# Index products of the late query block moved into the key projection's last slots, in a hybrid MLA and sparse attention step

**Profiler page.** The page is one execution under the profiler, slowest core; times in us unless marked ns, Lnnn a source line. Parts: engine busy times, 40 slices in busy tenths (PEclk is TensorE's granted clock), DMA queues, the critical chain, the costliest instruction groups (busy, mean ns, idle before and its releaser), DMA issues. The chain is left out here.

```text
span 812.7 us, 12886 instructions; the slowest of 8 cores (801.5 to 812.7 us)
## 1 busy us (share of the span) xinstructions
PE 719.0 (88%) x4843; PEld 644.7 (79%) x4843; DVE 495.4 (61%) x916; ACT 392.4 (48%) x668; POOL 272.8 (34%) x327
## 2 busy tenths in 40 slices
PE   4889999897866777888999999998889999999994
PEld 4879998676755554666677788997889999999994
DVE  3534542267787899759689997432364666666332
ACT  4744435264453545654544556565254444444442
POOL 0134255252284223300200002920034655656550
PEclk9989999699988889999799999999799999999998
DMA  8767535923631810032000022000718656646731
GB/s 249 248 201 232 157 117 164 224 88 116 197 109 47 179 48 1 1 62 42 20 1 1 1 94 116 1 1 1 208 35 212 191 161 173 189 127 186 203 109 54
DMA packets 113526, 92.76 MB, mean 114 GB/s; under 512 B 18188, under 2 KB 102996, under 8 KB 112728
## 3 DMA queue, kind: packets, MB, share of 16 engines
q1 hardware_dynamic: 113464, 91.93, 40.4%
HBM read 81.82 MB, written 8.00 MB: 111 GB/s over the span
## 5 line engine op out<-in xcount | busy, mean ns | idle before, releaser
L1913 POOL TENSOR_TENSOR fw_w_lo<-fh_stage,fw_w_hi 128x1024 fp32r<-128x1024 f32 (+1 forms) x38 | 111.7, 2941 | 108.5 <-ACT fw_w_hi L1906 108.5
L52 PE MATMUL ff_bank<-fh_h_hi,fw_w_hi 128*128 128x260 f32 x352 | 100.1, 284 | 0.9 <-PEq L77 0.8
L54 PE MATMUL ff_bank<-fh_h_hi,fw_w_lo 128*128 128x260 f32 x352 | 99.9, 284 | 0.0
L53 PE MATMUL ff_bank<-fh_h_lo,fw_w_hi 128*128 128x260 f32 x352 | 99.8, 283 | 0.0
L52 PE MATMUL pj_zp<-pj_wk_hi,pj_xt_hi 128*128 128x304 f32 x256 | 84.9, 332 | 13.0 <-DVE pj_wk_lo L1249 10.8
L1645 ACT ACTIVATE pre_probt<-at_p_t 128x512 f32<-128x512 f32 x96 | 52.2, 595 | 74.6 <-PE at_p_t L1532 74.4
L53 PE MATMUL pj_zp<-pj_wk_lo,pj_xt_hi 128*128 128x304 f32 x256 | 82.1, 321 | 0.0
L54 PE MATMUL pj_zp<-pj_wk_hi,pj_xt_lo 128*128 128x304 f32 x256 | 81.6, 319 | 0.0
L1906 ACT ACTIVATE fw_w_hi<-fh_stage 128x2048 fp32r<-128x2048 f32 (+1 forms) x38 | 64.0, 1686 | 28.1 <-PE ff_bank L54 21.8
L1913 DVE TENSOR_TENSOR fw_w_lo<-fh_stage,fw_w_hi 128x1024 fp32r<-128x1024 f32 (+1 forms) x38 | 44.1, 1163 | 49.2 <-ACT fw_w_hi L1906 49.2
L815 POOL TENSOR_TENSOR pj_xt_lo<-pj_xt,pj_xt_hi 128x1024 fp32r<-128x1024 f32 x15 | 36.4, 2427 | 109.5 <-ACT pj_xt_hi L845 84.5
(11 more groups left out here) (345 smaller groups left out, 1843.4 us busy)
## 6 DMA issues: line engine op xcount, KB each, us to landing
fh_stage<-in_w_gate SPq DMA_DIRECT2D x22, 512.0 KB, 5.1
fh_stage<-in_w_up SPq DMA_DIRECT2D x22, 512.0 KB, 6.2
fh_stage<-in_w_down SPq DMA_DIRECT2D x16, 704.0 KB, 4.7
pj_xt<-in_xT SPq DMA_DIRECT2D x17, 512.0 KB, 5.1
pj_x<-in_x SPq DMA_DIRECT2D x17, 512.0 KB, 3.9
pq_w<-in_w_q SPq DMA_DIRECT2D x11, 512.0 KB, 6.1
wo_raw<-in_w_o SPq DMA_DIRECT2D x8, 512.0 KB, 7.7
out_p_latent<-pj_zk SPq DMA_DIRECT2D x16, 128.0 KB, 1.7
```

Of the source, the lines that this page charges most:

```text
L52: pe.matmul(out, lhs[0], rhs[0], start=start, stop=False)
L53: pe.matmul(out, lhs[0], rhs[1], start=False, stop=False)
L54: return pe.matmul(out, lhs[1], rhs[0], start=False, stop=stop)
L1913: eng.tensor_tensor(self.w_lo[a][:, at], self.stage[a][:, at], self.w_hi[a][:, at].bitcast(F32), ALU.subtract).then_inc(self.s_wlo[half], 1)
```

**Old kernel.**

- time, median of 3 runs (range): 815.26 us (814.46 to 831.29)
- the profiled execution's own time: 814.48 us
- its span, slowest core (all cores): 812.7 us (801.5 to 812.7)
- busy PE, DVE, ACT, POOL: 719.0, 495.4, 392.4, 272.8 us
- one search pass over the late block's 2048 scores (L93, x31): 2.343 us
- granted PE clock, mean of that core: 0.948

**Reference program.**

```python
rel = jax.nn.relu(jnp.einsum('bqhd,bsd->bqhs', iqb, ik).astype(jnp.float32))
score = jnp.einsum('bqh,bqhs->bqs', iwb.astype(jnp.float32) * w_scale, rel)
adm = (qp[:, None] // CHUNK) >= k_chunk[None, :]
score = jnp.where(adm[None], score, -jnp.inf)
top_val, top_idx = lax.top_k(score, topk)
```

**Modification.** It takes 24 of the late block's 32 index units (the first 1536 keys) into `project`, slots 14 to 16 and the tail of 13, after the early block's 16. `HALVES` says how many units lie in each half of a slot. The Relu results rotate over four buffers in place of two. The late block's unit 1 of each head, 8 of the 24, is added on POOL. The last 8 units (keys 1536 to 2047) stay in `attend_prompt`, all added on VectorE. The sample's attention takes 16 pieces in place of 19, with up to five search bits each. The early search has 6 steps in the projection in place of 12, and its rest is spread over 18 uses in place of 16. The late search begins at use 18 with weight 1.2 in place of 0.4. The `w_kv` rows are staged in `VB` and no longer in `score`, and the late block's queries are loaded earlier.

```diff
-PIECES = list(range(14)) + list(range(15, 20))
+PIECES = 16
-SEARCH_FROM = 13
+SEARCH_FROM = 14
-EARLY_STEPS = 12
+EARLY_STEPS = 6
...
+        rel2 = at["rel2"]
+        rels = [rel[:, 0, :], rel[:, 1, :], rel2[:, 0, :], rel2[:, 1, :]]
...
+        index_all = [(0, h, u) for h in range(HI) for u in range(UNITS)]
+        index_all += [(1, h, u) for h in range(HI) for u in range(UNITS)] + [(1, h, UNITS) for h in range(HI)]
+        by_pool = [n == 1 and u == 1 for n, _, u in index_all]
+        HALVES = {11: (0, 4), 12: (4, 4), 13: (4, 3), 14: (3, 3), 15: (3, 4), 16: (4, 4)}
...
-            return share(list(range(HI * UNITS)), 2 * (i - INDEX_FROM) + c - 1, 4)
+            if i not in HALVES:
+                return []
+            first = sum(sum(x) for j, x in HALVES.items() if j < i) + (HALVES[i][0] if c else 0)
+            return list(range(first, first + HALVES[i][c]))
...
+            def index_add(q):
+                _, h, u = index_all[q]
+                pool.wait_ge(s_relu, q + 1)
+                r, to = rels[q % 4], at["score"][:, u * 512:(u + 1) * 512]
...
+                pool.tensor_tensor(r, r, weight, ALU.mult).then_inc(s_wtd, 1)
+                pool.wait_ge(s_wtd, added[q] - 1)
+                is_added(pool, before_q(q))
+                pool.tensor_tensor(to, r, to, ALU.add).then_inc(s_add_pool, 1)
...
-                        if q > 1:
-                            act.wait_ge(s_add, q - 1)
-                        act.activation(rel[:, q % 2, :], ibank[:, :], ACT.Relu).then_inc(s_relu, 1)
+                        if q > 3:
+                            is_added(act, q - 4)
+                        act.activation(rels[q % 4], ibank[:, :], ACT.Relu).then_inc(s_relu, 1)
...
-                bits(30, 28)
+                bits(30, 27)
...
-            if 7 <= j <= 13:
-                bits(20 - 3 * (j - 7), 18 - 3 * (j - 7))
-            if j == 15:
+            if 7 <= j <= 10:
+                bits(*((16, 12), (11, 8), (7, 3), (2, 0))[j - 7])
+            if j == 11:
                 choose_and_bound()
...
-    index = list(range(HI * late.U))
-    by_dve = [q % late.U < late.U - 1 for q in index]
-    INDEX_FILLS = len(index) // 2
+    index = list(range(HI))
+    INDEX_FILLS = len(index)
...
-    SEARCH_WEIGHTS = [0] * (INDEX_FILLS + 1) + [0.4] * (len(uses) - INDEX_FILLS - 1) + [2] * 8 + [4.4] * 8 + [1.4] * 7
+    EARLY_FILLS = 18
+    SEARCH_WEIGHTS = [0] * EARLY_FILLS + [1.2] * (len(uses) - EARLY_FILLS) + [2.2] * 8 + [4.4] * 8 + [1.4] * 7
```

More of the change, by code:

```diff
@@ L196, in w_k_used, with keys_used @@
         eng.wait_ge(s_ql, 1)
+    def keys_used(eng):
+        eng.wait_ge(s_sb, 1)
     def tensor(pe):
@@ L275, in sample_piece @@
                 mm.then_inc(s_sb, 1)
-            if j == 17:
+            if j == 13:
                 pe.wait_ge(s_exp, 2)
                 turn_probs(1)
-            if j == 18:
+            if j == 14:
                 pe.wait_ge(in_vb, 32)
@@ L284, in sample_piece @@
                 mm.then_inc(s_ob, 1)
-            if j == 19:
+            if j == 15:
                 pe.wait_ge(s_obt, 1)
@@ L330, in sample_piece @@
                     act.activation(mine[rows, 0:HA // 2, :], a_out[rows, :, x, :], ACT.Copy).then_inc(s_oat, 1)
-            if j == 16:
+            if j == 12:
                 exps(1)
-            if j == 17:
+            if j == 13:
                 take_probs(7, 1)
-            if j == 19:
+            if j == 15:
                 act.wait_ge(s_turn, 8)
@@ L390, in sample_piece @@
                 minimum(0, no_bias.broadcast_to([R, W]), -QK ** -0.5)
-                bits(27, 26)
+                bits(26, 24)
             if j == 5:
-                bits(25, 23)
+                bits(23, 20)
             if j == 6:
@@ L396, in sample_piece @@
                 normed(0, mixed[:, :], p_s[0:R, 0:KVL]).then_inc(s_mixed, 1)
-                bits(22, 21)
-            if 7 <= j <= 13:
-                bits(20 - 3 * (j - 7), 18 - 3 * (j - 7))
-            if j == 15:
+                bits(19, 17)
+            if 7 <= j <= 10:
+                bits(*((16, 12), (11, 8), (7, 3), (2, 0))[j - 7])
+            if j == 11:
                 choose_and_bound()
-            if j == 18:
+            if j == 14:
                 dve.wait_ge(s_ob, 1)
@@ L418, in vector @@
         return sample_piece
-    return loads, w_k_used, tensor, scalar, vector
+    return loads, w_k_used, keys_used, tensor, scalar, vector
 ITEMS = [0, 1, None] + list(range(2, TP))
@@ L549, in project @@
         s_ifill, s_relu, s_add, s_search = m.sem("index_filled"), m.sem("relu_done"), m.sem("rel_added"), m.sem("search_steps")
+        s_wtd, s_add_pool, s_iw1 = m.sem("rel_weighted"), m.sem("rel_added_pool"), pre["boot"]["iws"]
         s_boot_q, s_boot_w, s_boot_m = pre["boot"]["q"], pre["boot"]["w"], pre["boot"]["mask"]
@@ L557, in pieces, with is_added, before_q @@
             n = 2 * i + c - PIECES_FROM
-            return PIECES[n:n + 1] if n >= 0 else []
+            return [n] if 0 <= n < PIECES else []
         UNITS = SEQ // OWN // 512
+        LATE = [HI * UNITS, HI * UNITS * 2, HI * (2 * UNITS + 1)]
+        index_all = [(0, h, u) for h in range(HI) for u in range(UNITS)]
+        index_all += [(1, h, u) for h in range(HI) for u in range(UNITS)] + [(1, h, UNITS) for h in range(HI)]
+        by_pool = [n == 1 and u == 1 for n, _, u in index_all]
+        added = [sum(x == by_pool[q] for x in by_pool[:q + 1]) for q in range(len(index_all))]
+        HALVES = {11: (0, 4), 12: (4, 4), 13: (4, 3), 14: (3, 3), 15: (3, 4), 16: (4, 4)}
+        def is_added(eng, q):
+            eng.wait_ge(s_add_pool if by_pool[q] else s_add, added[q])
+        def before_q(q):
+            n, h, u = index_all[q]
+            return index_all.index((n, h - 1, u)) if h else None
         CHUNKS = [(0, NKEY // 2), (NKEY // 2, NKEY)]
         def index_units(i, c):
-            return share(list(range(HI * UNITS)), 2 * (i - INDEX_FROM) + c - 1, 4)
+            if i not in HALVES:
+                return []
+            first = sum(sum(x) for j, x in HALVES.items() if j < i) + (HALVES[i][0] if c else 0)
+            return list(range(first, first + HALVES[i][c]))
         def searched(i):
@@ L674, in load_attend @@
                 if part == 0:
-                    block_query(at["q_lo"][1], "iq", 1, s_boot_q)
                     w_k_used(sp)
@@ L682, in load_attend @@
                 if part == 1:
+                    keys_used(sp)
                     for half in range(2):
-                        to = at["score"][:, half * D:(half + 1) * D].rearrange("p (k n) -> p k n", k=2)
-                        sp.dma_start(to, io["w_kv"][:, half, :, :]).then_inc(s_boot_w[half], 16)
+                        sp.dma_start(at["w_parts"][half][2], io["w_kv"][:, half, :, :]).then_inc(s_boot_w[half], 16)
                 if part == 2:
@@ L757, in _ @@
                     sp.dma_start(at["iw"][:, :], scr["iw"][:, P:2 * P].rearrange("h t -> t h"), allow_slow_non_contiguous=True).then_inc(s_biw, 16)
+                if i == 9:
+                    block_query(at["q_lo"][1], "iq", 1, s_boot_q)
                 if 0 <= i - BOOT_FROM < 3:
@@ L806, in turned @@
                         pool.wait_ge(s_aadd, HA)
+            def index_add(q):
+                _, h, u = index_all[q]
+                pool.wait_ge(s_relu, q + 1)
+                r, to = rels[q % 4], at["score"][:, u * 512:(u + 1) * 512]
+                weight = at["iws"][:, h:h + 1].broadcast_to([P, 512])
+                if h == 0:
+                    pool.tensor_tensor(to, r, weight, ALU.mult).then_inc(s_add_pool, 1)
+                    return
+                pool.tensor_tensor(r, r, weight, ALU.mult).then_inc(s_wtd, 1)
+                pool.wait_ge(s_wtd, added[q] - 1)
+                is_added(pool, before_q(q))
+                pool.tensor_tensor(to, r, to, ALU.add).then_inc(s_add_pool, 1)
             pool.memset(ones[:, :], 1.0).then_inc(s_ones, 1)
@@ L824, in _ @@
                     pool.tensor_tensor(q_lo[:, :, :], q_lo[:, :, :].bitcast(F32), q_hi[:, :, :].bitcast(F32), ALU.subtract).then_inc(s_qlo, 1)
-                if i == BOOT_FROM + 2:
+                    pool.wait_ge(s_biw, 16)
+                    pool.tensor_scalar(at["iws"][:, :], at["iw"][:, :], (HI * DI) ** -0.5, None, ALU.mult).then_inc(s_iw1, 1)
+                    pool.wait_ge(s_iw1, 1)
+                for c in range(2):
+                    for q in index_units(i, c):
+                        if by_pool[q]:
+                            index_add(q)
+                if i == INDEX_FROM + 1:
                     pool.wait_ge(s_bqhi, 1)
@@ L975, in _ @@
                     act.wait_ge(s_mask, 1)
-                if i == BOOT_FROM + 1:
+                if i == INDEX_FROM:
                     act.wait_ge(s_boot_q, 32)
@@ L1038, in index_unit @@
             def index_unit(q):
-                h, u = divmod(q, UNITS)
+                n, h, u = index_all[q]
                 if q == 0:
```

(70 more changed lines are left out.)

3 lines of the change are left out of this document (1 added, 2 removed).

**Predicted.** VectorE was taken to set attention's pace, though TensorE is nearly full in the late heads, and TensorE that of the projection's last slots. 14 us off and 8 us added made 6 us less than before: 809 us, range 799 to 820.

**After the run.** New time over old: 1.0146, so slower.

The changed kernel takes 827.19 us (median of 10 runs, 825.51 to 827.98) against 815.39 us: the ratio is 1.0146, with a 95% interval of 1.0129 to 1.0162. It is slower by 12 us. The prediction had said 809 us, 799 to 820.

What follows compares the result with a forecast made beforehand.

Steps and rivals of the forecast that it cites:

- a new unit costs 0.5 to 0.6 us, and four buffers take away some of the waits: Projection: each of 24 units costs TensorE 0.5 to 0.6 us, 13 us in all; some waits for the Relu stay.
- its strongest way to the other side: Projection: colliding work makes each unit cost about 1 us, 24 in all; late heads gain only 5 us; total about 828 us.
- packed sample pieces and buffers take back 5 us of holes: Projection's last slots: four buffers and packed sample pieces remove perhaps 5 of TensorE's 15.6 us of holes.
- 13 us of adds leave, 10.5 us of search steps come; the first stretch hardly shortens: From 264 to 331 us: VectorE loses 16 adds, gains six search steps; the stretch shortens by 1 to 2 us.
- 16 us of late search fill VectorE's hole, and 13 us of gain follow in the heads: Attention: late search moves into VectorE's hole (331 to 372 us); gain 8 of 10 us in dense late heads, 5 elsewhere.

**Why the prediction was wrong.**

The prediction added 8 us in the projection and took 14 us from attention. The last slots of the projection (a slot is one row tile; 11 to 16 and the transposes behind them) grew from 89.0 to 104.8 us, by 15.8, and attention shortened by 2.4 us. Both terms were off, and in the same direction.

**The main cause.** The 24 index units moved into the projection (each two matmuls, a Relu and an add over 512 keys) cost 23.8 us there: without them that stretch took 81.0 us in place of 104.8, and the kernel 1.15% less than before the change instead of 1.46% more. Their matmuls alone cost 6.1 us. The other 17.7 us come after the product, 16.7 of them with the Relus and TensorE's waits for them and 1.0 with the adds. All units share one PSUM bank, so TensorE may not go on before ScalarE has read it, and ScalarE reaches that Relu only in the order of its list, up to 4 us after TensorE stopped. TensorE stands still, and its granted clock falls (0.90 and 0.89 in slots 15 and 16, against 1.00 with products only): slot 15 of core 5, 16.5 us against 10.4 with products only, has 4.0 us of standing still and 2.1 us of slower matmuls. With four banks for the last 14 units and all adds on VectorE slot 16 took 10.5 us, the time of the products alone, with all its Relus in it; of the 5.9 us by which slot 16 and the part behind it had been longer than with products alone, 4.2 us went and 1.7 us stayed. So there the cost is mainly the one bank together with GpSimd's list, and not ScalarE's time for the Relus. For slots 14 and 15 this is inferred from the same waits, as no run freed them.

**The step "a new unit costs 0.5 to 0.6 us, and four buffers take away some of the waits"** failed. The product's own cost was even smaller, 6.1/24 = 0.25 us. But the buffers lie behind the Relu and the bank before it; more buffers leave TensorE's wait for the Relu as it is. The price had stood in the profile: the 16 old units had 8.4 us of waits for the Relu in front of them. The prediction named about 1 us a unit as its strongest way to the other side, from the old units' busy time and waits, and that is what it was: 23.8/24 = 0.99 us. It should have been the likeliest case. That the case's total, 828 us, came so near to the 827 measured is luck all the same: it comes out as 815 + 24 - 11, so it took nothing off for the rest of the projection, which shortened by 8.0 us, and still counted some 11 us of gain in attention, of which 2.4 came.

**The step "packed sample pieces and buffers take back 5 us of holes"** was near in size only by luck. Without the late units the projection's stretch was 8.0 us shorter than before the change, but not by the packing: alone it emptied the 7.2 us hole, made the slots before it longer by as much, and left the stretch at 91.0 us against 89.0. Some 3 us of the 8.0 can be put down to the six search steps moved out to attention: putting them back lengthened the changed kernel's stretch by 2.8 us. The buffers and the new placing of the early units were not taken apart.

**The step "13 us of adds leave, 10.5 us of search steps come; the first stretch hardly shortens"** held. VectorE's adds in the uses (the 40 fillings of PSUM banks at attention's start) fell by 13 us. With twelve early steps kept in the projection the uses took 88.8 us in place of 97.7, and with the late search as late as before they took 92.0 us, 2.4 less than before the change.

**The step "16 us of late search fill VectorE's hole, and 13 us of gain follow in the heads"** is where attention was missed. The work went where it was said, but TensorE had next to nothing to give. The prediction said that it is nearly full in the late heads and still counted 8 of 10 us; on core 5 it had been busy 101.0 of the 103.0 us of the dense late and sparse early heads, and these took 100.5 us after the change: 2.5 us of gain. (Read by VectorE's marks the dense late heads gained 4.6 us and the sparse early ones lost 2.2.) The other half of the median's 5.1 us is the granted clock, which had been 0.90 to 0.96 in one or both of these stages on five of the eight cores and was full on all after the change; the prediction did not count it. The dense early heads gained 0.3 us, as they kept their seven late passes. And the hole was not free: with the late search as late as before the uses were 5.7 us shorter and attention as a whole 2.9 us shorter. In the uses TensorE waits for the low halves of the latents, which stand in VectorE's list among the passes; the late search lengthened one such wait from 12.5 to 15.2 us and added one of 1.9 us.

The sum, by stage: +15.8 in the projection's end, then +3.3, -0.3, -5.1 and 0 in attention make +13.7 us. The cores' own clocks put the last head 13.5 us later, and the time of the slowest core grew by 11.8 us.

**What to carry to other kernels.**

Work moved into an engine's spare time brings with it every engine it must hand over to. Count the hand-overs: with one PSUM bank each unit makes the producer wait for the reader's place in its list, whatever lies behind the reader; take the price of a unit from the old units' busy time and waits together. Before filling an engine's hole, look at what other engines wait for in that same list, and at what will hold the stage that is to be relieved; here TensorE had 2.0 us idle in 103.0, and 2.5 of some 13 us came back. When two chains are nearly as long, removing one shows nothing in the total: look at the slot, not at the time.

**What the runs showed of the hardware.**

A VectorE add whose two large inputs lie in SBUF and a GpSimd instruction of the same time hold each other up, and the one that starts second waits. On core 5 of the changed kernel the add takes 0.75 us where GpSimd does nothing (the seven in the uses) and where it starts first, and 2.89 us when it starts 0.05 us after a GpSimd subtraction of 2.40 us (timelines of VectorE and of GpSimd):

```profile
268.14 0.75 DVE L1229 SCALAR_TENSOR_TENSOR at_score<-at_rel,at_iws,at_score 128x512 f32<-128x512 f32 x1
269.31 2.89 DVE L1229 SCALAR_TENSOR_TENSOR at_score<-at_rel,at_iws,at_score 128x512 f32<-128x512 f32 x1 [0.43 <-ACT at_rel L921]
```

```profile
268.20 0.78 POOL L476 TENSOR_TENSOR pj_zk<-pj_tmp_key 128x24 f32<-128x24 f32 x1
268.95 0.23 POOL L477 TENSOR_TENSOR pj_zk<-pj_tmp_key 128x24 f32<-128x24 f32 x1
269.26 2.40 POOL L878 TENSOR_TENSOR at_KB<-at_VB,at_KB 128x1024 fp32r<-128x1024 f32 x1
```

The slow add ends at 272.20, 0.54 us after GpSimd's end at 271.66. The other way round, GpSimd's small addition of 24 columns takes 0.78 us when it starts 0.06 us after a VectorE add, and its next one, of the same size, 0.23 us. The Trainium skill, page "SBUF — State Buffer", section "Who interferes with whom", says that a VectorE instruction with two SBUF inputs contends with a GpSimd instruction that reads SBUF, that the port pair they share is an exclusive lock, and that the order of issue decides who blocks; the trace agrees, with 2.89 against 0.75 us one way and 0.78 against 0.23 us the other. What this cost the whole kernel was not taken apart.

A stop of TensorE has an after-effect: behind the hole of 3.96 us matmuls of 304 columns took 0.46 us each, where they had taken 0.30 us before it, and 0.30 us again from 253.62 us on. The Trainium skill, page "TensorE: Matmul & The Clock Gate", section "What's actually happening", describes a gate between 1.2 and 2.4 GHz that follows the engine's recent activity; the trace agrees, with a granted clock of 0.90 in the slot with the hole and 1.00 in the slot without one.
